# A kernel of two chained transformer blocks: the modulation products and the order of their loads

## The edit

It moves instructions of two lists, SP's and DVE's; no arithmetic is changed, added or dropped.

- SP, in the second group of down weights of each FFN: the `ada` load `a + 14` goes from behind down load 9 to behind down load 6.
- SP, early: `c_row` and the `ada` loads 0 to 2 go from behind ring load 15 to behind ring load 19, in front of the transfer of the skewed bias.
- SP, in the attention layer: the `ada` loads 18 to 20 go behind the first up and down loads of the second FFN.
- SP, at the end of the first layer of the second block: ring load 51 goes ahead of the `ada` loads 39 to 44.
- DVE, at the same place: the `ada(2)` of the b = 0 part and `modulation(1)`, `layer_gains(1)`, the memset and the copy go ahead of the whole loop over b.

```diff
--- before.py
+++ after.py
@@ -435,10 +435,8 @@
                 load_down(f, 0, FF_STEPS - 1)
                 for i in range(2, FF_STEPS):
                     load_down(f, 1, i)
-                    if 3 <= i < 6:
+                    if 3 <= i < 7:
                         load_ada(a + 8 + i, a + 9 + i)
-                    if i == 9:
-                        load_ada(a + 14, a + 15)
                 load_ada(a + 15, a + 18)
 
             for m, (k0, k1) in enumerate(FIRST):
@@ -455,14 +453,14 @@
             load_up(0, 0, 0, True)
             for n in range(8, 16):
                 load(n)
-            sp.dma_start(c_row[:, :], I["c_2"][0].partition_broadcast(P)).then_inc(S("c_in"), 16)
-            load_ada(0, 3)
             product(sp, 11)
             load_up(0, 1, 1, True)
             for i in (0, 1):
                 load_down(0, 0, i, True)
             for n in range(16, 20):
                 load(n)
+            sp.dma_start(c_row[:, :], I["c_2"][0].partition_broadcast(P)).then_inc(S("c_in"), 16)
+            load_ada(0, 3)
             sp.wait_ge(S("rows_out"), 16)
             row = 3 * P + 1
             sp.dma_start(bass.AP(skewed, 0, [[row, P], [P * row, 8], [1, 3 * P]]),
@@ -473,11 +471,10 @@
                 load(n)
             product(sp, 25)
             sp.wait_ge(S("tok_out"), 20)
-            load_ada(18, 21)
             for i in (0, 1):
                 load_up(1, i, 1 - i)
                 load_down(1, 0, i, True)
-            load_ada(21, 24)
+            load_ada(18, 24)
             for n in range(32, 36):
                 load(n)
             ffn_loads(1)
@@ -499,11 +496,9 @@
                     for n in range(40, 48):
                         load(n)
                 else:
-                    for n in range(48, 51):
+                    for n in range(48, 52):
                         load(n)
-                    load_ada(39, 45)
-                    load(51)
-                    load_ada(45, 48)
+                    load_ada(39, 48)
                     for n in range(52, 64):
                         load(n)
             sp.wait_ge(S("gains_set"), 2)
@@ -2667,9 +2662,13 @@
                     x = y2[:, 2 * m:2 * m + 2, :]
                     v.tensor_tensor(x, x, three(pb[m][:, :], 2), ALU.mult).then_inc(S("y2_conv"), 1)
 
-                if l == 0:
+                if l + 1 < DEPTH:
                     ada(2)
-
+                    ada(2)
+                    modulation(1)
+                    layer_gains(1)
+                    v.memset(rstd[:, T:T + 1], 1.0)
+                    v.tensor_copy(xr[:, :, T:T + 1], mod[:, l + 1, 0:DC].unsqueeze(2))
                 def gained_out(b, j):
 
                     dve.wait_ge(S("out_sq"), 4 * l + 2 * b + j + 1)
@@ -2701,8 +2700,6 @@
                         ins.then_inc(S("ms_done"), 1)
                         dve.wait_ge(S("ms_done"), 4 + 2 * l + b)
                         then(v.tensor_scalar(other, half, -0.5, None, ALU.mult))
-                        if l == b == 0:
-                            ada(2)
                         if l == 1:
                             dve.wait_ge(S("gain_in"), 16)
                             gained_out(b, 0)
@@ -2717,11 +2714,6 @@
                     dve.wait_ge(S("rstd_done"), nn + 1)
                     if l == 0:
                         v.tensor_scalar(diag[:, b, :], ident, y, None, ALU.mult).then_inc(S("diag_done"), 1)
-                        if b == 0:
-                            modulation(1)
-                            layer_gains(1)
-                            v.memset(rstd[:, T:T + 1], 1.0)
-                            v.tensor_copy(xr[:, :, T:T + 1], mod[:, 1, 0:DC].unsqueeze(2))
                     else:
                         dve.wait_ge(S("gained_out"), 2 * b + 2)
                         dve.wait_ge(S("tokens_cp"), 4)
```

## The program it belongs to

```python
c_act = jax.nn.silu(c)
for l in range(DEPTH):                                  # DEPTH = 2
    mod = c_act @ w_ada[l] + b_ada[l]                   # 3 * 1024 numbers
    shift, scale, gate = jnp.split(mod, 3, axis=-1)
    h = rmsnorm_2(x, g_pre[l]) * (1.0 + scale) + shift
    p = h @ w_in[l]
    ...                                                 # a 31-tap convolution, sparse attention
    y = jnp.concatenate([y_conv, y_attn], axis=-1) @ w_out[l]
    x = x + gate * rmsnorm_2(y, g_post[l])
```

## The kernel as it stood

| | before |
|---|---|
| median of 3 runs (lowest to highest) | 950.92 us (950.91 to 952.43) |
| time of the profiled execution | 950.92 us |
| its span, from the first to the last instruction | 949.1 us |
| PE busy | 936.4 us, 99% |
| DVE busy | 800.1 us, 84% |
| ACT busy | 278.1 us, 29% |
| moved by DMA | 171.80 MB, mean 181 GB/s |
| mean granted TensorE clock | 0.999 |

### One profiled run, no edit

How to read it: one execution, slowest core, us unless ns; L and a number is a source line. 1 busy time by engine, 2 the same in 40 slices (tenths; PEclk the granted TensorE clock), 3 DMA queues, 4 the chain that set the end, 5 groups by cost and what they waited for, 6 DMA issues and landing times.

```text
span 949.1 us, 16131 instructions
## 1 busy us (share of the span) xinstructions
PE 936.4 (99%) x6456; PEld 865.3 (91%) x6456; DVE 800.1 (84%) x1822; ACT 278.1 (29%) x622; POOL 0.7 (0%) x7
## 2 busy tenths in 40 slices
PE   8999999999999999999999999999999999999997
PEld 7888999999999988889999999999888878888876
DVE  3778879999998878778699999988799985899953
ACT  1033122221212112263122221220424563624561
POOL 0000000000000000000000000000000000000000
PEclk9999999999999999999999999999999999999999
DMA  8943455464634750657254645447933428443101
GB/s 302 409 183 117 177 180 211 167 244 155 257 145 154 231 215 1 270 210 289 108 223 157 243 170 231 176 156 244 338 132 102 163 90 289 167 146 108 36 1 45
DMA packets 36859, 171.80 MB, mean 181 GB/s; under 512 B 5032, under 2 KB 8880, under 8 KB 23344
## 3 DMA queue, kind: packets, MB, share of 16 engines
q1 hardware_dynamic: 35120, 167.72, 48.0%
q10 hardware_dynamic: 1664, 3.04, 0.9%
HBM read 169.69 MB, written 2.64 MB: 182 GB/s over the span
## 4 chain that ended last, share of the span: by engine, by line
PE 92%; DVE 4%; DMA 2%; ACT 1%; issue 1%; ACTq 0%; SPq 0%; DVEq 0%
PE bank L1354 26%; PE bank L1374 14%; PE bank L1039 9%; PE bank L1457 5%; PE bank L1668 4%; PE bank L1107 3%; PE bank L1572 3%; PE bank L1330 3%; PE bank L1553 3%; PE bank L1300 3%; PE bank L1114 3%; PE bank L1654 3%; PE bank L1050 1%; PE bank L1497 1%; DMA ring<-in_ring 1%; PE bank L1600 1%
## 5 line engine op out<-in xcount | busy, mean ns | idle before, releaser
L1374 PE MATMUL bank<-work,fring 128*128 128x128 f32 x1008 | 115.5, 275 | 0.0
L1374 PEld LDWEIGHTS bank<-work,fring 128*128 128x128 f32 x1008 | 114.0, 192 | 0.0
L2490 DVE SCALAR_TENSOR_TENSOR work<-work,cols 128x256 f32<-128x256 f32 x240 | 98.8, 477 | 1.0 <-ACT work L893 0.5
L1354 PE MATMUL bank<-sq,fring 128*128 128x128 f32 x640 | 84.5, 275 | 0.0
L724 ACT ACTIVATE work<-work,cols 128x256 f32<-128x256 f32 x88 | 47.8, 593 | 110.8 <-DVE work L2213 96.0
L1354 PE MATMUL bank<-ring,fring 128*128 128x128 f32 x640 | 78.1, 275 | 0.0
L1354 PE MATMUL bank<-sq,ring 128*128 128x128 f32 x640 | 78.0, 275 | 0.0
L1354 PEld LDWEIGHTS bank<-sq,fring 128*128 128x128 f32 x640 | 77.9, 192 | 0.0
L1354 PEld LDWEIGHTS bank<-ring,fring 128*128 128x128 f32 x640 | 74.8, 192 | 0.2
L1354 PEld LDWEIGHTS bank<-sq,ring 128*128 128x128 f32 x640 | 74.7, 192 | 0.0
L2232 DVE SCALAR_TENSOR_TENSOR work<-work,cols 128x256 f32<-128x256 f32 x176 | 71.5, 477 | 0.0
(11 more groups left out here) (416 smaller groups left out, 1725.5 us busy)
## 6 DMA issues: line engine op xcount, KB each, us to landing
ring<-in_ring SPq DMA_DIRECT2D x60, 1024.0 KB, 6.9
fring<-in_up SPq DMA_DIRECT2D x44, 1024.0 KB, 6.9
ada_w<-in_ada SPq DMA_DIRECT2D x48, 512.0 KB, 6.3
fring<-in_down SPq DMA_DIRECT2D x44, 512.0 KB, 4.5
ring<-in_ring SPq DMA_DIRECT2D x2, 800.0 KB, 6.7
bias_skewed<-bias_rows SPq DMA_DIRECT2D x1, 1536.0 KB, 12.8
consts<-in_consts ACTq DMA_DIRECT2D x1, 1128.0 KB, 15.1
ring<-in_ring SPq DMA_DIRECT2D x2, 512.0 KB, 4.7
```

The source lines that it names most:

```text
L1354: last = mm(bank[:, P * at:P * (at + 1)], w[:, k, P * c:P * (c + 1)], x[:, k, :], start=(k == 0), stop=(k == 3))
L1374: last = mm(bank[:, at + P * c:at + P * (c + 1)], w[:, P * c:P * (c + 1)], x, start=(i == 0 and at == 0 and c == 0), stop=(i == FF_STEPS - 1),
L2490: marks[c] = link(v.scalar_tensor_tensor(b_y[:, c, :], b_a[:, c, tap:tap + T], col("conv_w_2", 124 * l + 4 * tap + c), b_y[:, c, :], ALU.m ...
```

## A guess before measuring

PE, busy 936.4 of 949.1 us, was taken as the bound. Terms 15.1 + 9.1 + 2.0 + 2.5 = 28.7 us on 950.92 gave 979.6, say 980; likeliest case 975 to 988, over all 968 to 992.

## Measured

The edit cost 3.0% of the run time.

The changed kernel takes 979.6 us (median of 4 runs, 978.19 to 981.33) against 950.91 us (4 runs on the same chip, 950.52 to 952.43): ratio 1.030, 95% interval [1.028, 1.032]. It is slower by 28.7 us, the prediction's 28.7.

What follows compares the result with a forecast made beforehand.

Steps and rivals of the forecast that it cites:

- Ring load 51: End of the second block's first layer: `ada` loads behind load 51's wait make PE 15.1 us late, 13.8 to 16.5.
- The DVE edit: Same place: four last products, modulation and gains ahead of the roots are hidden by 3 us and cost nothing.
- Attention: Attention layer: load 18 behind 5 MB lands at 433.2 us, making PE 9.1 us late, at most 10.3.
- Rival (a): Attention layer: the 5 MB don't hold load 18 back, a small transfer may slip through; 969 us, chance 0.06.
- `ada` 14 behind down load 6: Both FFNs: down load 7 goes later, PE 1.0 us late at step 7 each; together 2.0, between 1.6 and 4.4.
- `c_row` and the loads 0 to 2: Early loads: 2 MB ahead of the skewed bias delay it about 5 us, hidden by 0.9 us; upper end 1.
- The clock: Half clock after two long stalls: 2 us in attention, 0.5 at ring load 51; bounds 0 and 5 together.
- (b): End of the second block's first layer: load 51 is released early and the large term falls; 964 us, chance 0.04.
- (c): Attention and ring load 51: (a) and (b) both hold, waits at DVE and PE go; 949.9 us, chance 0.02.
- (d): After the stalls: half clock lasts the rest of each stage, or the next layer starts out of step; 992 us, chance 0.08.

## Looking back

### Why the prediction came out

**Ring load 51: mechanism right, size 2 us too large.** Predicted 15.1 + 0.5, measured 13.0 in the changed kernel and 13.4 alone. DVE's wait is 12.92 us, PE's 10.49 and 1.11. The term that was off is when load 39 lands: taken as 797.4, measured 816.3 - 21.1 = 795.2 us on the clock of before. It took the durations of the earlier trace rows, 7.4 to 8.0 us, three loads with load 44 still in flight ahead of 51. Load 39 took 5.7 us; the low end of the range had taken 1.3 us off for this, and it was 2.2. That load 44 is the whole reason is not shown. The issue at 789.5 us and the chain behind the landing held: two gatings, the second one decides.

**The DVE edit: right.** It was to be hidden by 3 us; the diagonal is written from 834.73 us on and PE wants it at 837.55, 2.8 us of cover. Alone it moves nothing. The rest of its argument, that the 4.94 us wait lay under matmuls already, is shown by the same run.

**Attention: right.** 9.1 us of waiting predicted, 9.2 measured; load 18 landed at 433.6 on the clock of before, 433.2 predicted; with the clock 11.3, predicted 11.1. In the kernel with this edit alone it was 9.9 and 12.7. Rival (a), that small loads slip through, falls by the run with half of the bytes.

**`ada` 14 behind down load 6: right in kind, half a us short.** 2.0 predicted; 1.1 + 1.4 in the changed kernel, 0.9 + 1.2 alone. Down load 7 made DVE wait here:

```profile
DVE fring L2216 <- DMA fring<-in_down: 5.1, 1, 5.1
PE bank L1369 <- DVE fring L2218: 0.9, 1, 0.9
```

(waits between 320 and 345 us of the changed kernel).

**`c_row` and the loads 0 to 2: this step failed.** It gave 0 with an upper end of 1, hidden by 0.9 us. The changed kernel's profile lost 3.8 us, the kernel with this edit alone 0.97. The estimate that failed is the landing of the skewed bias behind 2 MB. It was set at 150.6 us: the landing of before and 5 us for the 2 MB, with the issue left at 132.7. SP's queue, the transfer in the kernel with this edit alone, and then the same in the changed kernel:

```profile
137.99 0.63 SPq L468 DMA_DIRECT2D bias_skewed<-bias_rows  x1
DMA to landing us min/median/max: 17.9/17.9/17.9
```

```profile
138.44 0.64 SPq L466 DMA_DIRECT2D bias_skewed<-bias_rows  x1
DMA to landing us min/median/max: 19.7/19.7/19.7
```

The late starts (3.1 and 3.5 us) taken off, SP issues the bias at 134.9 us in both, 2.2 us later than before: it is busy that long with the four transfers now in front (`c_row` and the loads 0 to 2). The prediction put this at nothing. The flight came as taken in the kernel with the edit alone, 17.9 us against 12.8 + 5, so the bias is there at 152.8 us, and the up weights behind it at 157.6 in place of 155.6, wanted at 156.49. In the changed kernel the flight was 1.9 us longer as well. Two windows of it:

```profile
154.00:155.00 1.00, 1.00 (x11) 1.00 (x10) 1.00 (x4) 0.18 (x1) 0.00 (x0) 1.00 1.30 205
158.00:159.00 1.00, 1.00 (x11) 1.00 (x11) 0.87 (x3) 0.28 (x1) 0.00 (x0) 1.00 0.97 410
```

Issued at 138.44, it is there at 158.1, that is 154.6 without the late start, 4 us later than set. The second row of the windows is a stretch of up loads: DMA engines full, 410 GB/s. The first is the bias: DMA engines as full, and 205 GB/s. It ran slowly before too (212 to 280 GB/s between 140 and 144 us), so its 12.8 us held that; why it took longer still in this execution is open. The up weights behind it are there at 158.9 us on the clock of before, in place of 155.6. PE waits 1.93 us, and then loses 1.9 us at half the clock:

```profile
167.16 2.55 PE L1349 MATMUL bank<-ring,fring 128*128 128x128 f32 x16 [1.93 <-DVE ring L1904]
169.51 3.12 PE L1349 MATMUL bank<-sq,ring 128*128 128x128 f32 x16
```

In four further profiles of kernels with this edit the bias was issued at 134.9 to 135.0 us on the clock of before and landed 17.9 to 18.5 us later, PE waited 0.7 to 1.3 us, and its matmuls behind took their usual 1.95 to 2.05 us; so the 3.8 us are one execution's, with a later bias and the clock's price on top, and 0.9 to 1.6 us is what this place cost in the other four. How much of it the median of the changed kernel holds is not settled by the times: without the edit the time is the same within the runs, and alone it costs 2.7 us (1.4 to 3.2) where its trace shows 1.0.

**The clock: size right, its reading too narrow.** Predicted 2 in attention and 0.5 in the other place; measured 2.1 (about 2.7 in the kernel with that edit alone) and 0. That there is none at ring load 51 is seen in the rows (the slow matmuls lie ahead of the second gating, for which PE waits 1.11 us more), and where they don't lie ahead of a wait it costs 1.85 us. But the prediction tied the fall to the 4.0 us at the end of the kernel, and saw two stalls in the change that were long enough. In the changed kernel's profile there were four; the last section has them.

**The sum.** 28.7 us came out because 2.6 us too much at ring load 51 (15.6 against 13.0) stood against 0.5 too little at `ada` 14, 0.2 in attention and the early edit's unpriced share. The way is the predicted one in the two large places; that the sum fell on 28.7 to the tenth is luck. The four places that the change stalls, by the changed kernel's profile, give 3.8 + 2.5 + 11.3 + 13.0 = 30.6; with 1 us for the early edit, as the other profiles have it, 27.8. The medians' 28.7 lies between. The kernels with one edit each add up to 13.7 + 12.3 + 2.7 + 3.6 = 32.3 us by their times, with nothing for the DVE edit, and to 13.4 + 12.7 + 1.0 + 2.1 = 29.2 by the places in their traces. The 3.6 us between the sum of the times and the whole are no more than the four intervals together leave open. Rivals (a), (b) and (c) fall with the two waits that stand in the trace; so does (d), because the clock was back after a few us each time and nothing was added after 837 us.

### What to carry to other kernels

A DMA queue is a list: an instruction that waits in it holds back every load behind it, and what a reordering costs is (release of the wait + the queue's own time to issue what stands in front + bytes ahead + flight time) less the moment at which the consumer wants the load, followed through the consumer's own in-order list to the engine that bounds the kernel. Here the loads for a side computation on DVE were moved behind a wait and behind 5 MB of weights, and because DVE takes them between two steps on which PE waits, PE paid for them almost in full. Four transfers put in front of another cost it 2.2 us before a byte is moved. And a wait of 2 us or more may cost more than its length.

### What the runs showed of the hardware

**PE's clock fell to 1.2 GHz after shorter idle times than thought, and after it had resumed.** Windows of the changed kernel in the first FFN, where PE had waited 1.93 us up to 167.16, and in attention, where it had waited 9.19 us up to 444.59:

```profile
168.00:169.00 1.00, 1.00 (x9) 1.00 (x9) 0.96 (x4) 0.34 (x1) 0.00 (x0) 0.78 0.97 406
170.00:171.00 1.00, 1.00 (x6) 1.00 (x6) 1.00 (x4) 0.00 (x0) 0.00 (x0) 0.50 1.00 410
172.00:173.00 1.00, 1.00 (x11) 1.00 (x10) 1.00 (x4) 0.05 (x1) 0.00 (x0) 1.00 0.00 0
...
438.00:439.00 1.00, 0.00 (x0) 0.00 (x0) 0.00 (x0) 0.00 (x0) 0.00 (x0) 0.60 0.99 406
444.00:445.00 1.00, 0.41 (x2) 0.41 (x3) 1.00 (x3) 0.89 (x4) 0.00 (x0) 0.50 0.58 86
448.00:449.00 1.00, 1.00 (x5) 0.84 (x4) 0.88 (x6) 0.23 (x1) 0.00 (x0) 0.78 0.57 229
```

In the long wait the clock falls while PE is idle (0.60 at 438) and is back at 449. After the short one it is full at the resumption, falls more than 1 us later, in the middle of work, and is full again at 172. The half clock followed waits of 1.93, 2.17, 2.60 and 8.10 us and more, and of 2.37, 2.41, 2.44 and 3.33 at the starts of four kernels. It did not follow waits of 0.65 to 1.71 us, and longer ones at the start did not always bring it: 1.99 us in the kernel before, 2.13 in the changed one, 2.29 with the attention edit alone, and 3.00 in the kernel with 20 filling matmuls. Behind that wait 24 matmuls of 256 columns take 5.42 us, 0.22 each:

```profile
9.46 5.42 PE L1077 MATMUL bank<-xg,ring 128*128 128x256 f32 x24 [3.00 <-DVE xg L1918]
```

In the first few us the durations are the witness and not the row of the clock: that row says 1.00 there, while the first eight matmuls of 256 columns take 3.78 us in the kernel before.

So the length of a wait alone does not say whether the clock falls; of two to three us it can. The price was 1.5 to 2.7 us each time, except where a wait hid it. The Trainium skill ("TensorE: Matmul & The Clock Gate", section "What's actually happening") says that activity releases the throttle and that throttled is the default; the traces agree in that every wait of 8 us and more ended with the clock at half, and it was full again within a few us of PE's work.

**The landing of a load is set by what stands ahead of it.** A 512 KB modulation load landed 3.5 us after issue at the quickest, 5.7 behind a ring load alone (load 39 in the changed kernel), 7.4 to 8.0 behind a ring load with another load in flight ahead of that the earlier trace rows, and 15.0 behind 5 MB. The transfer of the bias, between two places in DRAM, landed after 12.8 us before, 17.9 in the kernel with the early edit alone and 19.7 in the changed one; there the queue moved 166 to 265 GB/s between 150 and 157 us, at a share of the DMA engines of 0.85 to 1.30, where the weights draw about 400.
